# First gate block in buffers of its own, differential-attention chain on both token tiles at once, earlier latent-head outputs, norm rows in two column halves

**Trace summary.** The page is one execution under the profiler, slowest core; times in us unless marked ns, Lnnn a source line. Parts: engine busy times, 40 slices in busy tenths (PEclk is TensorE's granted clock), DMA queues, the critical chain, the costliest instruction groups (busy, mean ns, idle before and its releaser), DMA issues.

```text
span 1070.1 us, 14470 instructions
## 1 busy us (share of the span) xinstructions
PE 998.7 (93%) x5600; PEld 854.8 (80%) x5600; DVE 714.3 (67%) x1270; ACT 511.4 (48%) x897; POOL 48.1 (4%) x70
## 2 busy tenths in 40 slices
PE   6999879999999899988999999779998879999997
PEld 5878768888888898777888888678776768888886
DVE  3655668888785665667887886747777356666543
ACT  3455435555533355634555543344474356566432
POOL 5100020000000200011000000100000000000000
PEclk9999999999999999998999999989998989999999
DMA  8642419978693552235988786365221027676551
GB/s 285 221 127 79 117 46 303 264 222 267 232 344 109 173 187 98 85 106 160 281 233 259 248 291 236 110 176 171 102 79 41 18 61 207 187 197 188 181 183 39
DMA packets 191700, 184.97 MB, mean 173 GB/s; under 512 B 7131, under 2 KB 161014, under 8 KB 191633
## 3 DMA queue, kind: packets, MB, share of 16 engines
q1 hardware_dynamic: 188576, 175.85, 53.2%
q0 software_dynamic: 2768, 7.87, 2.5%
q10 hardware_dynamic: 288, 0.33, 0.1%
HBM read 182.97 MB, written 1.06 MB: 172 GB/s over the span
## 4 chain that ended last, share of the span: by engine, by line
PE 79%; DVE 11%; ACT 6%; issue 2%; POOL 1%; DMA 1%; SPq 0%; DVEq 0%; POOLq 0%; ACTq 0%
PE ps L1077 23%; PE ps L1029 15%; PE ps L1079 10%; PE ps L1409 4%; DVE wl L1776 3%; PE ps L1007 3%; PE ps L1008 3%; PE ps L1009 3%; PE ps L1115 2%; ACT wh L1521 2%; PE ps L1168 2%; PE ps L1076 1%; ACT probs L1545 1%; PE ps L1146 1%; PE ps L984 1%
## 5 line engine op out<-in xcount | busy, mean ns | idle before, releaser
L1077 PE MATMUL ps<-xhl,wh 128*128 128x512 f32 (+1 forms) x1104 | 375.5, 396 | 5.3 <-DVE xhl L1794 1.9
L1776 DVE TENSOR_TENSOR wl<-raw,wh 128x2048 fp32r<-128x2048 f32 (+4 forms) x145 | 315.0, 2175 | 96.3 <-ACT wh L1521 96.0
L1521 ACT ACTIVATE wh<-raw 128x2048 fp32r<-128x2048 f32 (+4 forms) x145 | 263.7, 1820 | 168.0 <-PE ps L1029 108.3
L1079 PE MATMUL ps<-xhl,wl 128*128 128x256 f32 (+1 forms) x966 | 268.0, 277 | 0.0
L1077 PEld LDWEIGHTS ps<-xhl,wh 128*128 128x128 f32 x1104 | 202.6, 192 | 41.5 <-issue 2.6
L1079 PEld LDWEIGHTS ps<-xhl,wl 128*128 128x128 f32 x966 | 186.0, 193 | 5.3
L1708 ACT ACTIVATE scratch<-scratch 128x256 f32<-128x256 f32 x66 | 27.6, 418 | 143.6 <-DVE scratch L1857 143.5
L1857 DVE TENSOR_TENSOR scratch<-ps,scratch 128x256 f32<-128x256 f32 x132 | 55.6, 421 | 55.0 <-ACT scratch L1702 55.0
L1007 PE MATMUL ps<-wh,xhl 128*128 128x384 f32 (+4 forms) x204 | 75.9, 372 | 12.5 <-DVE wl L1776 7.2
L1029 PE MATMUL ps<-wh,gh 128*128 128x512 f32 x264 | 84.1, 392 | 0.0
L1029 PE MATMUL ps<-wl,gh 128*128 128x512 f32 x264 | 83.3, 390 | 0.0
(11 more groups left out here) (269 smaller groups left out, 1369.6 us busy)
## 6 DMA issues: line engine op xcount, KB each, us to landing
raw<-in_w_down SPq DMA_DIRECT2D x33, 1024.0 KB, 5.0
adaw<-in_w_ada SPq DMA_DIRECT2D x24, 1024.0 KB, 7.5
raw<-in_w_gate SPq DMA_DIRECT2D x44, 512.0 KB, 4.1
raw<-in_w_up SPq DMA_DIRECT2D x44, 512.0 KB, 5.5
raw<-in_w_gate_up SPq DMA_DIRECT2D x44, 512.0 KB, 5.2
raw<-in_w_in SPq DMA_DIRECT2D x12, 768.0 KB, 4.6
raw<-in_w_in SPq DMA_DIRECT2D x8, 1024.0 KB, 5.1
raw<-in_w_o SPq DMA_DIRECT2D x8, 1024.0 KB, 4.9
```

Of the source, the lines that this page charges most:

```text
L1077: ins = mm(o, a[:, v, k, :], xhl[:, :, k, c], start=k == 0, stop=k == KC - 1)
L1079: mm(o[:, 0, :], b[:, v, k, :], xh[:, k, c], start=False, stop=False)
L1521: me.go(activation(halves(item)[0][:, 0:n], raw[:, ITEM[item] % NRAW, 0:n], ACT.Copy), wh_ready)
L1776: me.go(V.tensor_tensor(lo[:, 0:n], raw[:, ITEM[item] % NRAW, 0:n], hi[:, 0:n].bitcast(F32), ALU.subtract), wl_ready)
```

**Old kernel.**

- time, median of 3: 1070.66 us
- profiled execution: time, span: 1071.91 us, 1070.1 us
- mean granted TensorE clock: 0.977
- TensorE busy: 998.7 us, 93%
- VectorE busy: 714.3 us, 67%
- ScalarE busy: 511.4 us, 48%
- chain that ended last: TensorE 79%, VectorE 11%, ScalarE 6%
- DMA, mean over the span: 173 GB/s

**Computes.**

```python
def hybrid_layer(x, ...):                      # layers 0 and 1
    proj = x @ w_in                            # 1024 -> 2336
    a_in, b_in, c_in = jnp.split(proj, [A_COLS, A_COLS + B_COLS], axis=-1)
    o_a = dilated_mixture(...)                 # "A", 6 heads of 64
    o_b = diff_attention(...)                  # "B", 4 heads: probs(q1,k1) - lam * probs(q2,k2), times v
    o_b = rms_norm(o_b, subln_g, 1e-5) * (1.0 - lam_init)
    o_c = causal_attention(...)                # "C", 6 heads from normed latents
    heads = jnp.concatenate([o_a, o_b, o_c], axis=-1)
    h = layer_norm(ALPHA * x + heads @ w_o, ln1_g, ln1_b)
    ffn = (jax.nn.silu(h @ w_gate) * (h @ w_up)) @ w_down      # 1024 -> 2816 -> 1024
    return layer_norm(ALPHA * h + ffn, ln2_g, ln2_b)
```

**Patch.** Six things change. (1) The first gate block of layers 0 and 1 gets a hi and a lo buffer of its own (`first`), free once the last scores are done; its conversions move from the end of the mixer's list to places before the last `w_o` parts. (2) The conversion of the last `w_o` block by ScalarE moves behind the copy of T 16. (3) The two `out` stages of C move from behind T 12 and T 13 to before them. (4) The B outputs' sum, square and reduction take both tiles in one instruction each, and `subnorm` multiplies by the gain before it waits for the root, not after. (5) One `w_o` part moves behind the transposes of B. (6) The last instruction of each norm writes two halves of 512 columns, each with its own signal, and the transposes of a half wait for that half alone. The third layer's two RMS norms are split in the same way (the second of these is left out below, as are the raised counts of other waits on these signals).

```diff
@@ -272,24 +272,26 @@
     add(("wl", "win", 5, 0), ("T", 10))
     add(("S2", 12), ("V", 10))
     part(5, 1, 1)
-    add(("T", 11), ("S2", 14), ("V", 11), ("wo", (0,), 0))
+    add(("T", 11), ("S2", 14), ("V", 11), ("wo", (0,), 0), ("out", 2, 0), ("out", 2, 1))
     two("T", 12)
-    add(("out", 2, 0), ("out", 2, 1), ("wh", "win", 5, 1))
+    add(("wh", "win", 5, 1))
     add(("S2", 16), ("ht", 2, 0))
     two("V", 12)
     add(("wo", (1,), 0), ("wl", "win", 5, 1))
     two("T", 14)
     add(("S2", 18))
     two("V", 14)
-    add(("ht", 2, 1), ("wo", (2,), 0), ("wh", "wo", 0))
+    add(("ht", 2, 1), ("wo", (2,), 0))
     two("T", 16)
+    add(("wh", "wo", 0))
     two("V", 16)
     add(("wo", (5,), 0), ("wl", "wo", 0))
     two("T", 18)
+    add(("wh", "wo", 1))
     two("V", 18)
-    add(("out", 1, 0), ("out", 1, 1), ("out", 1, 2), ("out", 1, 3), ("out", 1, 4), ("wo", (6,), 0), ("wo", (7,), 0))
-    add(("wo", (0,), 1), ("wo", (1,), 1), ("subnorm",), ("wo", (2,), 1), ("wo", (5,), 1), ("ht", 1, 0), ("ht", 1, 1))
-    add(("wh", "wo", 1), ("wl", "wo", 1), ("wo", (3, 4), 0), ("wo", (6, 7), 1), ("wo", (3, 4), 1))
+    add(("out", 1, 0), ("out", 1, 1), ("out", 1, 2), ("out", 1, 3), ("wo", (6,), 0), ("wo", (7,), 0))
+    add(("wo", (0,), 1), ("wo", (1,), 1), ("subnorm",), ("wo", (2,), 1), ("wl", "wo", 1), ("ht", 1, 0), ("ht", 1, 1))
+    add(("wo", (5,), 1), ("wo", (3, 4), 0), ("wo", (6, 7), 1), ("wo", (3, 4), 1))
     return out
 
 
@@ -561,7 +563,7 @@
 
 SPLITS = [k for k in ITEMS if k[0] in ("win", "wo", "gu", "dn")]
 SPLIT = {k: m for m, k in enumerate(SPLITS)}
-OWN = [("wo", L, 3) for L in range(2)]
+OWN = [k for L in range(2) for k in (("wo", L, 3), ("gu", L, 0))]
 RING = [k for k in SPLITS if k not in OWN]
 SLOT = {k: m for m, k in enumerate(RING)}
 
@@ -679,6 +681,7 @@
         dmask = at("dmask", [P, 384])
         gh = at("gh", [P, FC, S], F32R, base)
         gl = at("gl", [P, FC, S], F32R, base + 4 * FC * S)
+        first = [at("first_hi", [P, SLOTW], F32R, base), at("first_lo", [P, SLOTW], F32R, base + 4 * (22 * S + C_IN))]
         own = [at("own_hi", [P, SLOTW], F32R, base + 4 * 10 * S), at("own_lo", [P, SLOTW], F32R, cbuf_at)]
         w1 = [at("w1_0", [P, 2, 1536], F32, cbuf_at), at("w1_1", [P, 2, 1024], F32, cbuf_at + 12288 + 3072)]
         w1[0] = w1[0][:, :, 0:1024]
@@ -793,14 +796,15 @@
         def halves(item):
 
             if item in OWN:
-                return own[0][:, :], own[1][:, :]
+                hi, lo = first if item[0] == "gu" else own
+                return hi[:, :], lo[:, :]
             m = SLOT[item] % NW
             return wh[:, m, :], wl[:, m, :]
 
         def wait_slot(eng, item):
 
             if item in OWN:
-                wait_full(eng, ("o", item[1], 2, 1))
+                wait_full(eng, ("s", item[1], 19) if item[0] == "gu" else ("o", item[1], 2, 1))
             elif SLOT[item] >= NW:
                 wait_released(eng, RING[SLOT[item] - NW])
 
@@ -950,11 +954,13 @@
 
             mm = nc.tensor.matmul
 
-            def to_columns(name, L, src, t):
+            def to_columns(name, L, src, t, rows=None):
 
                 for u in range(2):
                     key = (name, L, t, u)
                     b = claim(key)
+                    if rows:
+                        pe.wait_ge(rows, 2 * t + u + 1)
                     for c in range(4):
                         ins = nc.tensor.transpose(ps[:, b, c * P:(c + 1) * P], src[:, t, (4 * u + c) * P:(4 * u + c + 1) * P], ident)
                     fill(ins, key)
@@ -1087,16 +1093,13 @@
 
             def next_columns(L, t):
 
-                if L:
-                    pe.wait_ge(ev("norm2" if L < 2 else "norm_in", L - 1), t + 1)
-                else:
+                if L == 0:
                     pe.wait_ge(s_x[t], 16)
-                to_columns("xT", L, z if L == 2 else x, t)
+                to_columns("xT", L, z if L == 2 else x, t, ev("norm2" if L < 2 else "norm_in", L - 1) if L else None)
 
             def mid_columns(L, t):
 
-                pe.wait_ge(ev("norm1", L), t + 1)
-                to_columns("hT", L, z if L == 2 else x, t)
+                to_columns("hT", L, z if L == 2 else x, t, ev("norm1", L))
 
             def scores(L, k):
 
@@ -1813,8 +1816,10 @@
                 me.go(V.scalar_tensor_tensor(out=z[:, t, :], in0=x[:, t, :], scalar=mv[:, t, 0:1], in1=lnb[:, 0, :], op0=ALU.subtract, op1=ALU.mult))
                 dve.wait_ge(ev("rstd", ln, L), t + 1)
                 me.settle()
-                me.go(V.scalar_tensor_tensor(out=x[:, t, :], in0=z[:, t, :], scalar=rs[:, t, 0:1], in1=lnb[:, 1, :], op0=ALU.mult, op1=ALU.add),
-                      ev("resid", 1, 2) if (L, ln) == (1, 2) else ev("norm%d" % ln, L))
+                for h in range(2):
+                    n = slice(512 * h, 512 * h + 512)
+                    me.go(V.scalar_tensor_tensor(out=x[:, t, n], in0=z[:, t, n], scalar=rs[:, t, 0:1], in1=lnb[:, 1, n], op0=ALU.mult, op1=ALU.add),
+                          ev("resid", 1, 2) if (L, ln) == (1, 2) else ev("norm%d" % ln, L))
 
             def ada(q):
 
...
@@ -1884,7 +1889,9 @@
                             start(split, "gu", L, 0, 1)
                         mean_rms(t, "mid", 1)
                         dve.wait_ge(ev("rstd_mid"), t + 1)
-                        me.go(V.tensor_scalar(z[:, t, :], x[:, t, :], rs[:, t, 1:2], D ** 0.5, ALU.mult, ALU.mult), ev("norm1", L))
+                        for h in range(2):
+                            n = slice(512 * h, 512 * h + 512)
+                            me.go(V.tensor_scalar(z[:, t, n], x[:, t, n], rs[:, t, 1:2], D ** 0.5, ALU.mult, ALU.mult), ev("norm1", L))
                     columns("hT", L, t)
                 start(split, "gu", L, 1)
 
...
@@ -1938,31 +1947,31 @@
                         me.go(V.tensor_tensor(z[:, t, 0:512], z[:, t, 0:512], tw[:, t, :], ALU.add), ev("nsa_rows") if kind == "win" else None)
                         yield
                 if kind == "B":
+                    w = tw.rearrange("p t (h i d) -> p t h i d", i=2, d=HD)
+                    o = z[:, :, 384:640].rearrange("p t (h d) -> p t h d", d=HD)
+                    sq = tw[:, :, 0:256].rearrange("p t (h d) -> p t h d", d=HD)
                     me.settle()
-                    for t in range(TT):
-                        w = tw[:, t, :].rearrange("p (h i d) -> p h i d", i=2, d=HD)
-                        me.go(V.tensor_tensor(z[:, t, 384:640].rearrange("p (h d) -> p h d", d=HD), w[:, :, 0, :], w[:, :, 1, :], ALU.add))
+                    me.go(V.tensor_tensor(o, w[:, :, :, 0, :], w[:, :, :, 1, :], ALU.add))
                     yield
                     me.settle()
-                    for t in range(TT):
-                        me.go(V.tensor_tensor(tw[:, t, 0:256], z[:, t, 384:640], z[:, t, 384:640], ALU.mult))
-                    yield
+                    me.go(V.tensor_tensor(sq, o, o, ALU.mult))
                     me.settle()
-                    for t in range(TT):
-                        me.go(V.tensor_reduce(vb[:, t, :], tw[:, t, 0:256].rearrange("p (h d) -> p h d", d=HD), AX.X, ALU.add))
+                    me.go(V.tensor_reduce(vb[:, :, :], sq, AX.X, ALU.add))
                     me.settle()
                     me.go(V.tensor_scalar(vb[:, :, :], vb[:, :, :], 1.0 / HD, 1e-5, ALU.mult, ALU.add), ev("var_b", L))
+                    yield
 
             def subnorm(L):
 
+                o = z[:, :, 384:640].rearrange("p t (h d) -> p t h d", d=HD)
+                for t in range(TT):
+                    v = o[:, t]
+                    me.go(V.tensor_tensor(v, v, sg[:, L, :].unsqueeze(1).broadcast_to([P, B_H, HD]), ALU.mult))
                 dve.wait_ge(ev("rstd_b", L), 1)
-                for t in range(TT):
-                    o = z[:, t, 384:640].rearrange("p (h d) -> p h d", d=HD)
-                    me.go(V.tensor_tensor(o, o, rb[:, t, :].unsqueeze(2).broadcast_to([P, B_H, HD]), ALU.mult))
-                me.settle()
-                for t in range(TT):
-                    o = z[:, t, 384:640].rearrange("p (h d) -> p h d", d=HD)
-                    me.go(V.tensor_tensor(o, o, sg[:, L, :].unsqueeze(1).broadcast_to([P, B_H, HD]), ALU.mult), ev("normed_b", L))
+                me.settle()
+                for t in range(TT):
+                    v = o[:, t]
+                    me.go(V.tensor_tensor(v, v, rb[:, t, :].unsqueeze(2).broadcast_to([P, B_H, HD]), ALU.mult), ev("normed_b", L))
 
             def top_keys(r):
```

More of the change, by code:

```diff
@@ L1588, in gain_rows @@
             def gain_rows():
-                act.wait_ge(ev("resid", 1, 2), 2)
+                act.wait_ge(ev("resid", 1, 2), 4)
                 for v in range(2):
@@ L1693, in square_rows @@
                     else:
-                        act.wait_ge(ev("resid", 1, 2), t + 1)
+                        act.wait_ge(ev("resid", 1, 2), 2 * t + h + 1)
                     n = slice(512 * h, 512 * h + 512)
@@ L1903, in to_win @@
```

(6 more changed lines are left out.)

**Forecast.** TensorE, busy 93% of the span, bounds the kernel, so only its 71 us of standing still can be won; the terms sum to 16 us, counted as 10.5 us, giving 1060.2 us, range 1055.0 to 1066.5 us.

**After the run.** The changed kernel took 1055.87 us (median of 4, 1054.54 to 1057.2) against 1070.34 us of the kernel before beside it (median of 4, 1065.12 to 1072.46). The profiled execution took 1057.2 us, its span is 1055.4 us, and its mean granted clock 0.982 (0.977 before). It is the slowest of the four; the other three were granted 0.986 to 0.988.

What follows compares the result with a forecast made beforehand.

Steps and rivals of the forecast that it cites:

- C's outputs and the copy ahead: Layers 0 and 1: C's outputs ahead of T 12 save 2.9 us, ScalarE's copy ahead of the last conversion 2 us.
- The gate block's conversion ahead of the norm: End of the mixer, layers 0 and 1: with VectorE's conversion done earlier, the norm starts about 2.1 us sooner.
- the way to end slower: VectorE's 2.29 us conversion before B's columns fully delays the last output-product parts, and the halves gain nothing: 1073.5 us.
- The B chain is nearly off the path: B chain: off the path or nearly so, worth 0.5 us.
- A half row saves 0.6 us per tile: Norm's last instruction, 1.28 us, split in halves: the first transposes start 0.6 us sooner, once per tile.
- 1 us more at the first hand-over between layers: First hand-over between layers: 1 us more saved, beside the 3 us at the other norms.
- 3 us at the other norms: Other norms: halves cut perhaps 0.6 us per awaited full norm row and 0.35 us per RMS row, 3 us together.
- Waits taken away are partly found again, so count two thirds: Scores, softmax and copies are one chain, so removed waits partly return at the next: 16 us counts as 10.5 us.
- the sum of 16 us: All the expected savings in TensorE's waits added up, before counting about two thirds of them.

Runs made afterwards that it cites:

- the mixer's tail: Kernel before with only the gate block's own buffers and earlier conversions, B chain on both tiles at once, `wo (5,)` behind B's transposes: 1065.31 us against 1071.06 us.

**Why the prediction was right, and where it was wrong.**

The forecast was 10.5 us less; the kernel took 14.5 us less (ratio 0.9865, interval 0.9835 to 0.9896). The direction and the range were right. The main cause is that TensorE, busy 93% of the time, stands still less at the end of the attention part of layers 0 and 1. By the start times of the same matmuls in both traces, the way to the gate matmuls on the second token tile is 5.2 us shorter in layer 0 and 5.6 us in layer 1, 10.8 us of a span that shrank by 14.7 us (0.4 us of the 5.6 is clock). Over the whole span TensorE stands still 11.3 us less and is busy 3.4 us less with the same matmuls, at a mean granted clock of 0.982 and not 0.977.

- *C's outputs and the copy ahead are worth 5 us in two layers* (2.9 us of one wait, 2 us of the other) was right. Those two edits alone let the last output-product part start 2.57 and 2.56 us earlier, and moved the median from 1071.06 to 1063.8 us, 2.7 us of which the trace puts in the third layer's mixer (see below).
- *The gate block's conversion ahead of the norm is worth 2.1 us per layer* had the right size for the stage and the wrong owner. The gate block's own buffers, B's chain and the moved `w_o` part, put together into the kernel before, gave 2.1 and 2.2 us. But with the gate block put back in the ring, and the rest of the change kept, only 0.47 and 0.49 us per layer were lost to the gate matmuls (the median rose from 1055.87 to 1058.62 us). Put ahead of B's columns the conversion makes the joint part of the output product (`wo (3, 4)`) wait 0.80 us and start at 137.43 us; with the conversion behind them, it starts at 136.37 us. This delay had been named as the way to end slower; it is there, about 1 us in size, and eats most of what the free VectorE gives. The 1073.5 us named for that case don't follow from the prediction's terms: 2.29 us in two layers on top of 1070.66 us, less the 4.9 us of C's outputs and the copy, give about 1070 us.
- *The B chain is nearly off the path, 0.5 us in two layers* was undersized. With the gate block in the ring, the stretch up to the joint part is 3.37 us shorter than before, of which the edits on C and the copy give 2.57 us. The other 0.8 us per layer is left for B's chain and the part put behind B's transposes; neither was made alone, so how they share it isn't shown.
- *A half row saves 0.6 us per tile* was a little too much: from the rows' start to the columns' start it is 2.19 us against 2.67 us, so 0.48 us. Two instructions take 1.42 us where one took 1.28 us. The Trainium skill, in "VectorE: DVE Perf Modes", section "The TRN2 errata", says that VectorE pays a fixed cost per instruction, of which a long operand pays less in proportion; the 0.14 us agrees in kind. Taking the halves out of the changed kernel lost 0.81 and 1.03 us in the two layers.
- *1 us more at the first hand-over between layers* was half right. The changed kernel gained 1.56 us there, but 1.1 us of it comes from matmuls that ran at half clock before (granted clock 0.57 from 355 to 359 us) and at the full one after (1.00 from 353 to 357 us). In the kernel before these slow matmuls hid the rows, done by 358.0 us, in front of the transposes at 359.21 us. At the full clock TensorE does wait for them, and the halves are worth 0.48 us: the changed kernel without halves gained 1.08 us.
- *3 us at the other norms* was too much. TensorE's two waits for RMS rows fell from 9.1 to 8.1 us in all, and the start times show 0.7 us before the third layer and 0.4 us inside it.
- *Waits taken away are partly found again, so count two thirds* is the step that failed in its mechanism. The parts hardly overlap. To the gate matmuls the three groups made alone (C's outputs and the copy; the mixer's tail; the halves) give 5.0 us in layer 0, and together 5.2 us; in layer 1, without the 0.4 us of clock that each of these four profiles shows there, 5.1 and 5.2 us. That the discount still came near the waits is luck: the sum of 16 us had counted 4.2 us for the conversion where 1.0 us came, and 4 us at the other norms and the hand-over where 1.6 us came. All waits together gave about 12 us (5.2, 5.2, 0.5 at the hand-over, 1.1 at the RMS norms), against the forecast's 10.5 us.
- What the sum did not have at all is TensorE's clock, and that is most of the distance from 10.5 to 14.5 us. Of the 14.7 us between the two profiled spans about 3 us are the balance of stretches at half clock: 2.7 us lost at layer 0's first gate blocks, and won 1.1 us at the hand-over, 0.9 us around layer 1's first gate blocks, 1.4 us at the third layer's first blocks and 2.7 us in its mixer, where the instructions are the same (less 0.4 us at its gate blocks). With eight idle transposes put into a 1.4 us wait of TensorE in each of layers 0 and 1 the loss in layer 0 was gone (0.01 us in place of 2.71 us), and the kernel took 1052.3 us.

What stays open: why the kernel before has more of these stretches on its path in most executions. Its 20 runs in the two comparisons with the experiments range from 1064.62 to 1073.5 us, with mean clocks from 0.986 at the fast end to 0.977 at the slow one. The single parts' medians (7.3, 5.7 and 7.7 us) sum to 20.7 us, more than the 14.5 us of the whole; the start times up to the gate matmuls do not have this surplus.

The third layer's gain of 2.7 us is not the change's own work as far as the profiles tell. The kernels with C's outputs and the copy alone, with the mixer's tail alone and with the halves alone have it too (2.70, 2.69 and 2.69 us), though the first two leave that layer as it is; the changed kernel with the gate block in the ring and the one without halves, which have most of the change, lack it (0.01 and -0.09 us). It is a half-clock stretch that falls on this mixer or elsewhere. Each kernel has one profile, so whether its other executions have the stretch is not known.

**What to carry to other kernels.**

Price each hand-over from the stage's own rows, and when the waits come at different moments on different engines, test whether they add before discounting them; here they did, and a blanket discount hid terms that were too large. A conversion moved off one chain lands on another: look at what stands behind it in the same engine's list (0.5 us won per layer where 2.1 us were counted). When a change shortens waits of a TensorE that is otherwise full, look at where its clock drops before and after: here eight throw-away transposes in a 1.4 us wait in each of two layers went with a median 3.6 us lower, and with 4.2 us won by the start times behind those two waits.

**What the runs showed of the hardware.**

TensorE's clock fell to its lower level (granted 0.50, 1.2 GHz of 2.4) for stretches of 3.4 to 10.2 us, in an engine that is busy 93% of the span. In the changed kernel it stood still for 1.43 us before tile 1's transposes and 0.64 us behind them, and the next 5 us were granted 0.50; with the first of these waits filled down to 0.46 us they were granted 1.00. This agrees with the Trainium skill, "TensorE: Matmul & The Clock Gate", section "What's actually happening": "the default state is throttled, and activity releases the throttle."

A wait of such a length does not always bring the drop. The kernel before stood still for 1.47 us at 112 us and was granted 0.66 from 112 to 117 us; the kernel with the mixer's tail alone had the same 1.47 us wait and was granted 1.00 in these 5 us.

What such a stretch costs depends on what lies behind it. The two kernels just named start the joint `w_o` part within 0.15 us of each other, so the stretch at 113 us cost nothing. In the third layer's mixer the changed kernel lost 2.18 us to one from 789 to 796 us and had 2.17 us of it back at the next waits, by the start times against the kernel with the idle transposes, which had none there; the kernel before had a stretch that began 9 us further on in the same work and lost 2.7 us for good. In layer 0 it was 2.71 us in the changed kernel, where no wait followed in which it could hide.
